# Delta rule in 64 x 64 chunk tiles, and the state decayed and updated by one VectorE instruction for each head

### What does this kernel compute?

```python
t_inv = lax.linalg.triangular_solve(eye + lower, eye, left_side=True, lower=True, unit_diagonal=True)
u = t_inv @ vb                                   # per head and chunk, 64 x 64 @ 64 x 128
w = t_inv @ (kb * jnp.exp(gc)[..., None])
def step(state, inp):                            # state: 128 x 128 for each head
    v_new = u_i - w_i @ state
    o_i = qd_i @ state + a_i @ v_new
    state = state * gl_i[..., None, None] + kd_i.T @ v_new
    return state, o_i
```

### Which lines change?

1. Each small square product of the delta rule is cut to its two 64 x 64 chunk blocks. Heads 0 and 1 now stand on partitions 0 to 63 and heads 2 and 3 on 64 to 127, and the row has four slots of 64 (chunk, head of the pair). One step is eight products (`chunks`, `QUADS`), by turns on the upper and lower half of the partitions, and the element-wise operations on it work on 128 x 256 values. Transposes become products with the identity (`chunks_T`, `tokens_first`, `factor_rows`). w is written for the two halves into two PSUM banks. ScalarE copies w and v_new in two instructions each.
2. `gdn_update` is two products, 256 columns wide, over zero-padded v_new. VectorE then makes the new state with one instruction for each head, state x decay + update, and no longer multiplies the state during `gdn_read`. The decays of all chunks come from two more small products in `decay_sums`.
3. `slab_G` shrinks by 4 rows, and `ring` gets a fourth slot. Unit 3 is loaded without waiting for `low_first`.
4. `gdnq` is two pieces of one unit each, not one of two. `q_T` stands between them, after the first two `conv_taps`.
5. `ab_rows` is written by VectorE with the norm factor in it, not by ScalarE. `norm_squares` of the memory stands later, and `decay_sums` two pieces later.
6. `memk_norms` stands behind `gdn_gram` 0, `q_conv` and `q_silu` further back, `FILLED` has other numbers: one more `sbv` piece stands ahead of `solve_rows`, and `sbv`'s last ahead of `inv_T` 0.

```diff
-        self.own_stage("gdnq", 4, KT, 0, whole=True)
+        self.own_stage("gdnq", 4, KT, 0)
...
-    steps[2:2] = [("memk_T", m) for m in range(MT)] + [("silu", 1), ("q_conv",), ("q_silu",)]
+    steps[7:7] = [("q_silu",)]
+    steps[4:4] = [("q_conv",)]
+    steps[2:2] = [("memk_T", m) for m in range(MT)] + [("silu", 1)]
+    steps[1:1] = [("memk_norms",)]
...
-        RING = 3
+        RING = 4
...
-        slab_G = sb("slab_G", [P, 19, UW])
+        slab_G = sb("slab_G", [P, 15, UW])
...
+            load(3)
             sp.wait_ge(S["low_first"], 1)
-            load(3)
...
+            QUADS = [(c, b, a) for c in range(2) for b in range(2) for a in range(2)]
+
+            def chunks(dst, lhs, rhs):
+                for c, b, a in QUADS:
+                    r, n = half_of(a), 2 * c + b
+                    ins = pe.matmul(dst[r, n, :], lhs[r, n, :], rhs[r, n, :], start=True, stop=True)
+                return ins
...
+            def tokens_first(dst, src):
+                for c, b, a in QUADS:
+                    ins = pe.matmul(dst[half_of(a), 2 * c + b, :], src[:, 2 * a + b, half_of(c)], ident, start=True, stop=True)
+                return ins
...
-                    four(pah[3], g_C[n], g_T).then_inc(S["inv_X_done"], 1)
+                    chunks(pac[3], g_C[n], g_T).then_inc(S["inv_X_done"], 1)
...
-                    four(pah[3], conv_tile(0, t), None, transpose=True).then_inc(S["g_kT_done"], 1)
+                    tokens_first(pah[3], conv_tile(0, t)).then_inc(S["g_kT_done"], 1)
...
-                    for h in range(H):
-                        ins = pe.matmul(pah[0][r, h, :], g_wT[:, h, r], g_state[:, h, :], start=False, stop=True,
-                                        skip_group_check=True)
+                    for b in range(2):
+                        for a in range(2):
+                            ins = pe.matmul(pah[0][half_of(a), 2 * c + b, :], g_wT[:, 2 * a + b, half_of(c)],
+                                            g_state[:, 2 * a + b, :], start=False, stop=True, skip_group_check=True)
...
-                        for h in range(H):
-                            ins = pe.matmul(pah[2][:, h, :], conv_tile(0, t)[r, h, :], g_vnew[r, h, :], start=True, stop=True)
+                        for b in range(2):
+                            ins = pe.matmul(by_head(pah[2])[:, :, b, :], conv_tile(0, t)[:, 2 * c + b, :], vnew_pairs[:, b, :, :],
+                                            start=True, stop=True)
...
-                elif stage == "ab":
-                    act.activation(ab_rows, src[0:4 * H, :], ACT.Copy).then_inc(bank_free[bank], 1)
...
+                elif stage == "ab":
+                    dve.wait_ge(S["piece_done"], p["done"])
+                    dve.wait_ge(S["rows_ready"], 1)
+                    dve.tensor_tensor(ab_rows, src[0:4 * H, :], norm_rows[0:4 * H, :], ALU.mult).then_inc(bank_free[bank], 1)
...
-                        link(dve.tensor_tensor(g_state, g_state, per_head(gl[:, t, :, c]), ALU.mult))
...
-                        dve.tensor_tensor(g_state, g_state, pah[2], ALU.add).then_inc(S["g_state"], 1)
+                        for h in range(H):
+                            ins = dve.scalar_tensor_tensor(out=g_state[:, h, :], in0=g_state[:, h, :],
+                                                           scalar=gl[:, h // 2, t, c, h % 2:h % 2 + 1], in1=pah[2][:, h, :],
+                                                           op0=ALU.mult, op1=ALU.add)
+                        ins.then_inc(S["g_state"], 1)
```

More of the change, by code:

```diff
@@ L128, in own_stage @@
             units.append(len(self.units) - 1)
[L129 to L134, removed]
+            self.pieces.append(dict(stage=name, j=0, bank=bank, use=self.bank_uses[bank], k0=k, kts=kts, half=None,
+                                    units=units[-1:], first=opens and k == 0, last=closes and k + kts == total))
     def pieces_of(self, name):
         return [n for n, p in enumerate(self.pieces) if p["stage"] == name]
-PARAM_COLS = dict(g1=8, gm=8, g2=8, g_gdn=1, g_sbq=1, g_sbk=1, g_mq=1, g_mk=1, conv=CONV * 3 * H, alog=H, dtb=H)
-CONST_NAMES = ["ident", "ones", "neg_ones", "tri_inc", "tri_after", "neg_tri", "fold", "block", "block_tri"] + \
-    [f"join{b}" for b in LEVELS]
+PARAM_COLS = dict(g1=8, gm=8, g2=8, g_gdn=1, g_sbq=1, g_sbk=1, g_mq=1, g_mk=1, conv=CONV * 3 * H, alog=2, dtb=2)
+CONST_NAMES = ["ident", "ones", "neg_ones", "tri_inc", "tri_after", "neg_tri", "fold"]
+CHUNK_NAMES = ["tri", "block", "block_tri"] + [f"join{b}" for b in LEVELS]
 FILLER = ["gate_mem", "memv", "memv", "memv", "memv", "gate_mem", "memv", "memv", "memv", "memv"] + ["sbv"] * 16 + [
@@ L204, in make_timeline @@
     dense(2)
+    step("norm_squares", 0, MT)
     for j in range(2, H):
@@ L228, in make_timeline @@
     dense_to("gdnv")
-    step("q_T")
     for j in range(2):
         step("conv_taps", H + j)
+    dense(1)
+    step("q_T")
     dense_to("gdnq")
@@ L237, in make_timeline @@
     dense_to("memk")
-    step("memk_norms")
     filler = []
@@ L631, in own_piece @@
                     pe.wait_ge(S["own_scaled"], 1)
-                    kts = UNITS[p["units"][0]]["kts"]
-                    for kt in range(KT):
-                        ins = pe.matmul(bank[0:QIN, :], h_own[:, kt, :], unit_ap(p["units"][kt // kts], kts)[:, kt % kts, :],
+                    for k in range(p["kts"]):
+                        kt = p["k0"] + k
+                        ins = pe.matmul(bank[0:QIN, :], h_own[:, kt, :], unit_ap(p["units"][0], p["kts"])[:, k, :],
                                         start=kt == 0, stop=kt == KT - 1)
@@ L791, in _ @@
                     t = i[0]
-                    rows, gram = pah[3 - 2 * (t % 2)], pah[2 * (t % 2)]
+                    rows, gram = pac[3 - 2 * (t % 2)], pac[2 * (t % 2)]
                     pe.wait_ge(S["factors_ready"], 1)
@@ L1585, in shape_constants @@
     mats.append(row % BLOCK == np.arange(BLOCK)[None, :])
-    mats.append((row < 4 * H) & (row % (2 * H) == np.arange(2 * H)[None, :]))
+    half, kind, head = (v.reshape(1, -1) for v in np.meshgrid(np.arange(2), np.arange(2), np.arange(2), indexing="ij"))
+    mats.append((row < 4 * H) & (row % (2 * H) == kind * H + 2 * half + head))
     mats.append(row == 32 * np.arange(H)[None, :])
```

239 lines of the change are left out of this document (147 added, 92 removed), and 4 rows, old and new, of the table FILLED.

### What does the profiler show before the change?

How to read it: one execution, slowest core, us unless ns; L and a number is a source line. 1 busy time by engine, 2 the same in 40 slices (tenths; PEclk the granted TensorE clock), 3 DMA queues, 4 the chain that set the end, 5 groups by cost and what they waited for, 6 DMA issues and landing times.

```text
span 398.1 us, 4363 instructions; the slowest of 8 cores (387.5 to 398.1 us)
## 1 busy us (share of the span) xinstructions
PE 352.1 (88%) x1720; PEld 219.2 (55%) x1720; DVE 182.0 (46%) x401; ACT 109.9 (28%) x176; POOL 0.2 (0%) x4
## 2 busy tenths in 40 slices
PE   2799997979597979796969999999987899999995
PEld 2588782656434647575858778687663233333331
DVE  1461434947992477787484555443344111000100
ACT  3347517082232434710222223522211000000000
POOL 0000000000000000000000000000000000000000
PEclk9999999899879899896999999999999888888887
DMA  7999941435508864403006996740999999999951
GB/s 162 250 330 322 310 157 57 157 105 212 195 16 234 293 212 151 156 11 105 2 1 213 324 336 291 270 153 1 314 310 324 346 338 340 345 339 347 338 250 26
DMA packets 13541, 86.04 MB, mean 216 GB/s; under 512 B 1616, under 2 KB 1616, under 8 KB 4176
## 3 DMA queue, kind: packets, MB, share of 16 engines
q1 hardware_dynamic: 13520, 85.75, 64.6%
HBM read 85.48 MB, written 0.26 MB: 215 GB/s over the span
## 4 chain that ended last, share of the span: by engine, by line
PE 69%; DVE 18%; DMA 5%; ACT 4%; issue 2%; SPq 1%; DVEq 0%; ACTq 0%
PE dense L660 26%; PE mixer L669 6%; PE dense L569 6%; DMA ring<-in_stream 5%; PE dense L570 5%; PE dense L571 5%; DVE w_lo L1284 2%; PE dense L634 2%; DVE conv_kv L1365 2%; PE mixer L911 2%; PE mixer L894 2%; PE mixer L667 2%; PE mixer L831 2%; PE mixer L660 2%; DVE slab_G L1504 1%
## 5 line engine op out<-in xcount | busy, mean ns | idle before, releaser
L1284 DVE TENSOR_TENSOR w_lo<-ring,w_hi 128x1024 fp32r<-128x1024 f32 x23 | 28.0, 1224 | 37.8 <-ACT w_hi L982 37.2
L569 PE MATMUL dense<-hT,w_hi 128*128 128x512 f32 x88 | 36.9, 419 | 4.5 <-DVE w_lo L1284 2.4
L660 PE MATMUL dense<-late_ring,slab_G 128*64 128x512 f32 x136 | 36.9, 701 | 0.0
L570 PE MATMUL dense<-hT,w_hi 128*128 128x512 f32 x88 | 35.7, 405 | 0.0
L571 PE MATMUL dense<-hT,w_lo 128*128 128x512 f32 x88 | 35.5, 404 | 0.0
L982 ACT ACTIVATE w_hi<-ring 128x1024 fp32r<-128x1024 f32 (+1 forms) x24 | 24.4, 1020 | 24.7 <-DMA ring<-in_stream 18.7
L660 PE MATMUL dense<-mixers,slab_G 128*64 128x512 f32 x104 | 28.1, 701 | 0.3 <-DVE slab_G L1560 0.3
L669 PE MATMUL mixer<-slab_G 128*128 128x128 f32 x192 | 26.1, 283 | 2.3 <-DVE slab_G L1533 2.3
L669 PEld LDWEIGHTS mixer<-slab_G 128*128 128x128 f32 x192 | 23.0, 191 | 7.3 <-issue 4.3
L569 PEld LDWEIGHTS dense<-hT,w_hi 128*128 128x128 f32 x88 | 17.2, 196 | 13.6 <-issue 6.5
L660 PEld LDWEIGHTS dense<-late_ring,slab_G 128*64 128x64 f32 x136 | 10.9, 156 | 22.8 <-issue 22.8
(11 more groups left out here) (269 smaller groups left out, 517.9 us busy)
## 6 DMA issues: line engine op xcount, KB each, us to landing
ring<-in_stream SPq DMA_DIRECT2D x32, 1024.0 KB, 7.8
late_ring<-in_stream SPq DMA_DIRECT2D x27, 1024.0 KB, 12.7
mixers<-in_stream SPq DMA_DIRECT2D x13, 1024.0 KB, 15.6
ring<-in_stream SPq DMA_DIRECT2D x4, 512.0 KB, 13.3
slab_G<-in_x SPq DMA_DIRECT2D x2, 1024.0 KB, 21.8
mixers<-in_x_T SPq DMA_DIRECT2D x3, 512.0 KB, 12.3
mixers<-in_mem_T SPq DMA_DIRECT2D x1, 1024.0 KB, 18.6
slab_G<-in_mem SPq DMA_DIRECT2D x1, 1024.0 KB, 21.5
```

What stands on the lines that cost most here:

```text
L569: pe.matmul(dst, lhs[0], rhs[0], start=first, stop=False)
L570: pe.matmul(dst, lhs[0], rhs[1], start=False, stop=False)
L660: ins = pe.matmul(bank[half_rows(half), 0:n], a, w[:, k, half * n:(half + 1) * n], start=first, stop=last)
L1284: dve.tensor_tensor(low, raw, high.bitcast(F32), ALU.subtract).then_inc(S["low"], 1)
```

### How long did it take before?

| | us |
|---|---|
| median of 3 runs (400.01 to 402.74) | 401.32 |
| the profiled execution | 399.83 |
| its span on the slowest core (5) | 398.1 |
| spans of the 8 cores | 387.5 to 398.1 |
| TensorE busy | 352.1 (88%) |
| VectorE busy | 182.0 (46%) |
| ScalarE busy | 109.9 (28%) |
| bytes read from HBM | 85.48 MB |

### What happened to the run time?

Change in run time: -4.6%.

| | before | after |
|---|---|---|
| median of 4 runs each, us | 400.66 | 380.81 |
| ratio, 95% interval | | 0.9537 (0.9437 to 0.9636) |
| span of the slowest cores (before: 5; after: 4 and 5) | 398.1 | 380.3 and 379.9 |
| TensorE busy, slowest core | 352.1 | 339.3 |
| VectorE busy, slowest core | 182.0 | 166.7 |

The account below looks back on a forecast made before the run. Chains between TensorE and VectorE were taken to bound up to `solve_rows`, then number and length of products. Gains 12.0 + 0.5 + 0.3 + 3.4 = 16.2 gave 383.6, or 385.1 against the median; range 375 to 397.

Parts of the forecast that it names:

- 66 us to the first `gdn_gram`: Front, 66 to 139 us: shorter waits and a higher clock save 12.0 us (bounds 5 and 16).
- The clock: Front, 66 us to first `gdn_gram`: 1.8 of 5.1 us lost to the lower clock come back (bounds 0 and 5).
- To `solve_rows`: 139 to 207.7 us: shorter VectorE instructions save 6, the new order loses 5.5, so 0.5 shorter (bounds -5 and +6).
- at `gdn_beta` 1 it waits as today: Ahead of `solve_rows`: TensorE's wait at `gdn_beta` 1, 3.4 and 3.2 in sum, stays, behind VectorE's `silu` of 2.29.
- Recurrence: 207.7 to 306.4 us: shorter small steps and reads, less transposes, array-size changes and waits, save 3.4 (bounds -8 and +7).
- The -2.4 for changes of array size: Recurrence: changes between whole and halved arrays cost 0.2 each, three more for each tile, 2.4 us lost.
- Worth nothing: Recurrence, state update: the decay multiply was covered by `gdn_read`, so dropping it gains nothing; four exposed instructions lose 0.5.
- Hidden by 10 us: Tail, 306.4 to the end: transfers end at 364, the last needed near 374, so they cost 0.
- rival 5: Tail: transfers become the bound; excluded by 10 us unless a unit takes over 3.5 us; no chance given.
- Rivals 1 and 2: Recurrence: halves don't run side by side, 396.8, chance 0.12; or each turn costs 0.2, about 440, chance 0.04.
- Rival 3: 139 to 189 us: chains take more, `memk_norms` late and clock down; gain falls by 8 to 393, chance 0.14.
- rival 4: Waits overlap better, all 6 us of VectorE count, front clock up: 25 us gained, 376, chance 0.10.

Follow-up runs that it names:

- the turns: Changed kernel with each step's eight products ordered all upper partitions, then all lower, not by turns: 396.24 us lowest of five, 409.73 median.
- the products alone: Changed kernel plus an unused block of products ahead of `inv_T` 0: 64-column rounds take 0.48 us by turns, 0.61 not, 0.48 with two banks.
- The first comparison: Changed kernel against the kernel before, first measurement: 380.81 us beside 400.66, ratio 0.9537.
- the second of the same kernel: Changed kernel, unedited, measured again against the kernel before on another chip: 393.32 us beside 395.58, ratio 0.9953.

### Why was the prediction right, and where it wasn't?

385 was forecast against 401.3, a gain of 16.2; 18.6 by the ratio, 18.2 in the traces. The time lies in the range, and the two large terms had the right sign and order, but the closeness is partly luck: 2.2 of the 18.2 are the start of core 5, which the change hasn't made, and the misses below cancel. By the terms:

- **66 us to the first `gdn_gram`, 12.0 forecast, 13.2 measured.** Of the 12.0, 10.2 were waits and 1.8 the clock. Two rows on core 5 part the 13.2 (columns of the earlier trace rows), after and before:

```profile
44.29:123.40 79.11, 75.28 (x380) 47.05 (x379) 58.08 (x141) 31.95 (x50) 0.00 (x0) 1.00 0.67 202
46.47:138.82 92.35, 80.37 (x327) 49.61 (x327) 56.94 (x134) 32.17 (x50) 0.00 (x0) 0.93 0.49 165
```

  8.1 are idle time, 5.1 are busy time at the higher clock. The waits gave less than 10.2: `ab_rows` 0.7 for 1.0 (the wait is 1.4 and was 2.1), and the idle 1.5 ahead of `gdnq` is new. The clock, which I took at 1.8, was the mis-sized term; 1.7 of its 5.1 stand in `gdnq`. The transfer's 2.7 is gone, but not for the fourth slot, as three do.
- **To `solve_rows`, +0.5 forecast, -1.8 measured.** This step failed. The shorter instructions came as worked out (0.281 and 0.421 us; VectorE busy 31.5, and 38.8 in the 50 us of the earlier trace rows), and so did the idle time ahead of `memk_T` (5.2, forecast some 5). But "at `gdn_beta` 1 it waits as today" misread the trace. In the kernel before, the 3.4 and 3.2 stand ahead of `gdn_beta` 0, 2 and 3, none ahead of `gdn_beta` 1, and a wait for a low part, which the earlier trace rows leave out, is in the stage too:

```profile
PE dense L569 <- DVE w_lo L1284: 3.0, 1, 3.0
```

  Together they are 9.5, they are gone in the changed kernel, and 5.2 and 4.3 stand in their place: 9.5 idle both times. The chain ahead of `gdn_beta` 1 goes through ScalarE and `silu`; moving `silu` 1 bought 4.8 (47.85 to 43.06). The 1.8 are all TensorE's busy time (40.87, now 42.69): one `sbv` piece more, of 1.4, which the sum credits to the recurrence and takes for covered by waits here, and 2.2 for the decay rows (eight products, not four transposes, and four more at L858), less what the grams and the higher clock gave.
- **Recurrence, 3.4 forecast, 4.3 measured,** from terms that miss both ways. Busy time fell by 7.7 (93.36 to 85.66, up to the first `br_gdn` piece) and idle time rose by 3.5. The same place in the kernel before as the rows above show after:

```profile
226.75 1.16 PE L669 MATMUL mixer<-slab_G 128*128 128x128 f32 x8
227.84 1.16 PE L911 MATMUL mixer<-slab_G,conv_kv 64*128 64x128 f32 x8
...
229.94 2.05 PE L669 MATMUL mixer<-slab_G 128*128 128x128 f32 x16
231.92 1.94 PE L660 MATMUL dense<-late_ring,h_own 128*64 128x512 f32 x8
```

  A step took 1.09 (two took 1.98) where I had 0.89, and takes 0.61 (two take 1.08) where I had 0.5. Over the twenty steps of `inv_X` and `inv_P` the mean was 1.01 and is 0.62. Both prices were too low, and their difference was right: with `own_gram` these steps give 8.3 for 8.2. The -2.4 for changes of array size was counted twice, since the steps before paid for a change as well. kT, vT and `inv_T` cost 3.9 for 3.7, the reads gave some 3 for 3.4. The waits cost 3.5 as forecast, but made up otherwise: ScalarE's copies 1.0 and not 2.4, L1533's successor 0.7 less and not 0.6 more, the state 0.7, and 2.6 at the first tile (L1588, L1225, L1611) that no term had. The dense products beside all this took 1.1 more, at a clock of 0.98 where 1.00 stood. That halves work side by side was the right reason only in part: by turns a record costs 0.029 with 64 columns as with 8.
- **The state update.** "Worth nothing", and 0.5 lost where it is exposed: 0.4 was measured in the changed kernel, 1.1 in the kernel before.
- **The tail.** Unchanged on core 5, and transfers end near 366 there (364 forecast; the DMA share is 0.08 from 365 to 378). "Hidden by 10 us" holds for cores 4 and 5, at clock 0.82. On the six others, at 0.96 to 1.00, TensorE waits 3.5 to 7.4 us for the stream; rival 5, which I excluded, is the bound there. It was so in the kernel before: cores 0, 1, 6 and 7 wait 4.8 to 8.6 us there. I had read one core, the one where TensorE is slowest.

Rivals 1 and 2 are settled by the turns and by the products alone. Rival 3 was right in sign: the stage lost 1.8, not 8. Of rival 4 the clock of the front came true.

What the prediction hadn't at all is that the granted clock of the stages behind 130 us differs between comparisons, by more than any term of the sum. The first comparison didn't meet it; the second of the same kernel did.

A version with `gdn_beta` 0 earlier and `silu` 1 behind `gdn_beta` 2 is faster than the changed kernel in the same comparison: 370.33, 0.9387 of before, where the changed kernel had 393.32 and the one with `gdn_beta` 0 earlier and the update in two instructions 374.68.

### What carries over to other kernels?

Ask of each instruction that a change shortens who waits for it, and read for each wait at which step it stands; here VectorE had 7 us less to do in a stage in which TensorE stayed idle for 9.5, and moving one instruction of 2.3 us to where nobody waited took 4.8. That 7 us alone, without the new order, was not measured. When small products replace large ones, count records as well as columns, and give the two halves by turns. And read the tail on a core at full clock as well as on the slowest, since they can have different bounds.

### What did the runs show of the hardware?

- A record with 64 x 64 weights costs 0.029 us by turns, with 64 columns as with 8, and 0.038 not by turns with 64. With 128 columns it is 0.055 and 0.066, and the same with 128 x 64 weights. A product of 128 x 128 costs 0.111 a record (0.89 / 8).
- The Trainium skill, TensorEngine Tiling (Array Packing), Restrictions and Gotchas, says that different row tiles cannot access the same PSUM bank simultaneously. The trace shows no such limit where the two row tiles write different partitions of one bank by turns: 0.48 a round, and 0.48 with two banks.
- The same kernel was granted a clock near 0.8 for 150 us on all eight cores of a profiled execution in one comparison and not in another, while the kernel before had a mean of 0.97 beside it.
